# Identity and first tile on a second queue, tile 0 on its own keys, sample products between output products, expert 0's split partly in stage two

### What does this kernel compute?

```python
def mix_inputs(x, norm_g, w_in):            # q, k, v, u, vg from one projection, 1024 -> 1792
    z = rmsnorm(x, norm_g) @ w_in
    ...
def swa_prompt(q, k, v, sinks):             # blocks of 128; keys of the own and the previous block
    pad = ((0, 0), (1, 0), (0, 0), (0, 0), (0, 0))
    kk = jnp.concatenate([jnp.pad(kb, pad)[:, :-1], kb], axis=2)
    vv = jnp.concatenate([jnp.pad(vb, pad)[:, :-1], vb], axis=2)
    scores = jnp.einsum('bnqkgd,bnskd->bnkgqs', qb, kk) * (HEAD_DIM ** -0.5)
    mask = (diff >= 0) & (diff <= WINDOW) & (kpos >= 0)
    p = sink_softmax(scores, mask[None, :, None, None], ...)
    ...
def hier_moe(h, ...):                       # top group of 4, then the top 2 of its 8 experts
    for e in range(N_EXPERTS):
        hid = jax.nn.silu(t @ w_gate[e]) * (t @ w_up[e])
        y = y + combine[:, e:e + 1] * (hid @ w_down[e])
    ...
# layer:  x += [attention || gMLP] @ w_out ;  x += hier_moe(rmsnorm(x)) ;  y = rmsnorm(x)
```

### What does the change do?

- The identity, tile 0's rotation table and tile 0 of x are sent from ScalarE's queue at the start, and ScalarE runs one small activation ahead of its first wait. The other constants are one transfer, after the weights. The mask of the first tile, and two VectorE memsets, are gone. The orders of the first splits on ScalarE and VectorE change.
- Tile 0 takes scores, softmax, transposes and values over its own 128 keys alone.
- The sample rows' products with the cache stand, two or one at a time, between the chunks of an output half.
- Three of the four splits of expert 0's gate and up weights move from behind the router's table into stage two at tile 6 (`T_A`), on ScalarE and VectorE. Buffers change places for that: `wg_hi1`, `wg_hi2`, `y_t0` and `y_t1`.
- In the router's last chain, the ranks are read from PSUM directly, one operation of the second choice goes, and four columns of the table are made by ScalarE. `keep_busy(10)` (products that nobody reads) becomes `keep_busy(20)`. The gate weights' arithmetic stands ahead of the last split of expert 0.

```diff
 # constants: C_MF (2*P columns) removed, C_CS (T*HD columns) right behind the identity
+        def keys(t):
+            return P if isinstance(t, int) and t == 0 else 0
 # sync
-            sp.dma_start(x_t[:], rows(x_rows, 0)).then_inc(s_x, 16)
-            sp.dma_start(cst[:, 0:P], consts[:, 0:P]).then_inc(s_id, 16)
             for n in range(1, N_WI):
                 load_wi(n)
-                if n == 3:
-                    sp.dma_start(cst[:, C_TR:], consts[:, C_TR:]).then_inc(s_cst, 16)
-            sp.dma_start(cst[:, P:C_TR], consts[:, P:C_TR]).then_inc(s_small, 16)
+            sp.dma_start(cst[:, C_CS + HD:], consts[:, C_CS + HD:]).then_inc(s_small, 16)
 # tensor: scores, transposes and values of tile 0
-                        last = nc.tensor.matmul(psS[:, (2 * kv + c) * 256:(2 * kv + c + 1) * 256],
-                                                qT[rows_, 2 * g + c, :], kT[rows_, :],
+                        last = nc.tensor.matmul(psS[:, (2 * kv + c) * 256 + keys(t):(2 * kv + c + 1) * 256],
+                                                qT[rows_, 2 * g + c, :], kT[rows_, keys(t):],
...
+                    if keys(t):
+                        transposes(lambda j: s_t[g][:, 2 * b + j, P:2 * P], 2, psT[b]).then_inc(s_pTp, 1)
...
-                for k in range(2):
+                first = keys(t) // P
+                for k in range(first, 2):
 # tensor: sample products (each takes one sample row now)
+                elif (t, h) in ((3, 1), (5, 1)):
+                    for c in range(DC):
+                        last = out_chunks(t, h, (c,))
+                        (sample_scores if t == 3 else sample_values)(c)
+                    last.then_inc(s_op, 1)
...
-                if t == 3:
-                    sample_scores()
-                elif t == 5:
-                    sample_values()
+                out_half(t, 1)
+                if t == 5:
                     sample_out()
-                out_half(t, 1)
 # tensor: the router's table
-            keep_busy(10)
+            keep_busy(20)
...
             pe.wait_ge(s_rv, 6)
+            pe.wait_ge(s_tc, 1)
 # scalar
+            act.dma_start(cst[:, 0:C_CS + HD], consts[:, 0:C_CS + HD]).then_inc(s_id, 16)
+            act.dma_start(x_t[:], rows(x_rows, 0)).then_inc(s_x, 16)
+            act.wait_ge(pool_step, 1)
+            nc.scalar.activation(small[:, 4:5], small[:, 3:4], ACT.Copy)
...
+            x_hi(0)
             split(0)
-            x_hi(0)
             split(1)
...
                 square2(t)
+                if t == T_A:
+                    act.wait_ge(s_sp, 7)
+                    act.wait_ge(s_kvout, 5 * 16)
+                    for p in range(3):
+                        gate_up_hi(0, 0, p)
...
+            act.wait_ge(s_rv, 4)
+            for k in range(2):
+                one = one_e[:, k, T_A:T, :]
+                nc.scalar.activation(rhs_t[:, k, T_A:T, 0:NE], one, ACT.Copy, scale=cst[:, C_PR:C_PR + 1])
+                last = nc.scalar.activation(rhs_t[:, k, T_A:T, 2 * NE:3 * NE], one, ACT.Copy, scale=float(k + 1))
+            last.then_inc(s_tc, 1)
...
-            gate_up_hi(0, 0, 0)
             act.wait_ge(s_idx, 3)
-            gate_up_hi(0, 0, 1)
-            gate_up_hi(0, 0, 2)
             gate_up_hi(0, 0, 3)
 # vector
-            nc.vector.memset(kT[:], 0.0)
-            nc.vector.memset(v_t[:], 0.0)
...
-                    dve.wait_ge(s_cst, 16)
+                    dve.wait_ge(s_id, 16)
+                    split(4)
                 rope_q(t)
...
-                    split(4)
                     split(5)
+                    split(6)
+                    split(7)
                 rope_k(t)
...
-                    split(6)
-                    split(7)
                     set_up()
...
-            split(0)
             x_lo(0, 0)
             x_lo(0, 1)
+            split(0)
             split(1)
...
-                first_of(eq, a, b, 8, i2, oh)
+                step(stt(out=eq, in0=eq, scalar=-64.0, in1=numbers(a, b, 8), op0=ALU.mult, op1=ALU.add))
+                step(red(i2[:, t], eq, AX, ALU.min))
...
-                    step(cp(rank_s[:, 0:T_A].rearrange("p t e -> p (t e)"), psS[:, 0:T_A * NE]))
-                    rank_of(0, T_A)
+                    rank_of(0, T_A, psS)
...
 # vector, the end of stage2(6), behind h_rows(6)
+                elif t == T_A:
+                    for p in range(3):
+                        gate_up_lo(0, 0, p)
...
-            for p in range(N_PIECE):
-                gate_up_lo(0, 0, p)
-            g_lo(0)
-            gate_up_lo(1, 1, 0)
-            gate_up_lo(1, 1, 1)
             dve.wait_ge(s_sa, 5)
             gsum = c9[1]
...
             tt(w_of[:, 1, :], c9[8][:], hi[:], ALU.mult)
+            gate_up_lo(0, 0, 3)
+            g_lo(0)
+            gate_up_lo(1, 1, 0)
+            gate_up_lo(1, 1, 1)
```

More of the change, by code:

```diff
@@ L71 @@
 C_ID = 0
-C_MF = C_ID + P
-C_MR = C_MF + 2 * P
+C_CS = C_ID + P
+C_MR = C_CS + T * HD
 C_IO = C_MR + 2 * P
@@ L80 @@
 C_TILE = C_INV + T
-C_CS = C_TILE + T
-C_END = C_CS + T * HD
+C_END = C_TILE + T
 class Region:
@@ L139, in build @@
         r2 = Region(nc, base, 114688, 147456)
-        r3 = Region(nc, base, 147456, 212800)
+        r3 = Region(nc, base, 147456 + 8 * P, 212800)
         cst = r3.take("cst", [P, C_END], F32)
@@ L250, in build @@
         m_bf = s3b.take("m_bf", [P, T, NE], BF16)
-        rank_s = s3b.take("rank_s", [P, T, NE], F32)
+        s3b.at += 4 * T * NE
         tmp_e = s3b.take("tmp_e", [P, T, NE], F32)
@@ L279, in build @@
         xg += [Region(nc, base, at, at + 4 * D).take(f"xg{2 + n}", [P, D], F32) for n, at in enumerate([49152, 53248])]
-        y_t = [s4.take(f"y_t{b}", [P, D], F32) for b in range(2)]
-        wg_hi = [s3.take(f"wg_hi{b}", [P, 2, 2, FE], F32R) for b in range(2)]
+        wg_hi = [s3.take("wg_hi0", [P, 2, 2, FE], F32R)]
+        wg_hi += [s4.take(f"wg_hi{b}", [P, 2, 2, FE], F32R) for b in (1, 2)]
+        wg_hi.append(s3.take("wg_hi3", [P, 2, 2, FE], F32R))
         sg = s4.take("sg", [P, FE], F32)
@@ L308, in of_round, with own_pT @@
             return ap.rearrange("p (k r c) -> p r k c", k=NKV, r=2)[:, r]
+        def keys(t):
+            return P if isinstance(t, int) and t == 0 else 0
+        def own_pT(b):
+            return pT[:, 4 * b:4 * b + 4, :].rearrange("p (c k) q -> p k c q", k=2)[:, 1]
         def x1(t):
@@ L404, in build @@
         s_idx = sem("s_idx")
+        s_tc = sem("s_tc")
         s_wg = [sem(f"s_wg{n}") for n in range(4)]
@@ L850, in t_p @@
                         pe.wait_ge(s_pTa if b == 0 else s_pTv, 2 * t + 1)
-                    transposes(lambda j: s_t[g][:, 2 * b + j // 2, (j % 2) * P:(j % 2 + 1) * P], 4, psT[b])\
-                        .then_inc(s_pTp, 1)
+                    if keys(t):
+                        transposes(lambda j: s_t[g][:, 2 * b + j, P:2 * P], 2, psT[b]).then_inc(s_pTp, 1)
+                    else:
+                        transposes(lambda j: s_t[g][:, 2 * b + j // 2, (j % 2) * P:(j % 2 + 1) * P], 4, psT[b])\
+                            .then_inc(s_pTp, 1)
             def pv(t, g):
@@ L867, in pv @@
                         last = nc.tensor.matmul(psO[d, 2 * g * P:2 * (g + 1) * P].rearrange("p (c q) -> p c q", c=2),
-                                                v_t[:, k, d], p, start=(k == 0), stop=(k == 1), skip_group_check=True)
+                                                v_t[:, k, d], p, start=(k == first), stop=(k == 1), skip_group_check=True)
                 last.then_inc(s_pv, 1)
@@ L922, in _, with sample_scores @@
             stage1(T_P - 1)
[L925 to L928, removed]
+            def sample_scores(b):
+                if b == 0:
+                    pe.wait_ge(s_qT, T)
+                    pe.wait_ge(s_kT, T)
+                    pe.wait_ge(s_sm, 2 * T_P)
                 for g in range(NKV):
                     r = slice(g * HD, (g + 1) * HD)
[L931 to L934, removed]
+                    last = nc.tensor.matmul(psS[:, 512 * g + 4 * b:512 * g + 4 * b + 4], kcT[r, b, :], qT[r, :, b],
+                                            start=True, stop=True, skip_group_check=True)
+                if b == N_SAMPLE - 1:
+                    last.then_inc(s_sp, 1)
             def sample_rows():
@@ L946, in sample_weights, with sample_values @@
                     .then_inc(s_sp, 1)
[L948 to L958, removed]
+            def sample_values(b):
+                if b == 0:
+                    pe.wait_ge(s_sv, 8)
+                    pe.wait_ge(s_vc, 16)
+                    pe.wait_ge(s_v, T)
+                    nc.tensor.matmul(psO[:, 0:64], v_new[0:N_SAMPLE, :], d_s[:], start=True, stop=False, skip_group_check=True)
+                o = psO[:, 0:64].rearrange("p (g r) -> p g r", g=NKV)[:, :, 4 * b:4 * b + 4]
+                q = pT_s[:].rearrange("p (g r) -> p g r", g=NKV)[:, :, 4 * b:4 * b + 4]
```

(52 more changed lines are left out.)

21 lines of the change are left out of this document (6 added, 15 removed).

### Where does the old version spend its time?

One profiled execution on the slowest core, in us unless ns is written; L12 is line 12 of the kernel. 1 busy time (PEld: TensorE's weight loads), 2 busy tenths in 40 slices (PEclk: granted clock), 3 DMA queues, 4 the chain that ended last, 5 costly groups with the idle time before them and its releaser, 6 DMA issues.

```text
span 757.0 us, 11928 instructions
## 1 busy us (share of the span) xinstructions
PE 692.4 (91%) x3851; PEld 556.0 (73%) x3851; DVE 567.7 (75%) x878; ACT 449.2 (59%) x691; POOL 155.8 (21%) x154
## 2 busy tenths in 40 slices
PE   5899999999999999999987999999999999999700
PEld 3577778778778678888877788888888888888500
DVE  4845846747658895373676999999999999999757
ACT  6553463453455642131224888888888888888423
POOL 1010110100100101000003133333333333331343
PEclk9999999999999999999998999999999999999955
DMA  8960710110102626415259899999999999996557
GB/s 334 335 207 1 193 57 0 56 52 4 55 30 89 215 95 257 159 60 167 84 184 354 322 368 379 388 395 381 401 385 385 373 402 389 377 378 249 224 190 288
DMA packets 50489, 175.23 MB, mean 231 GB/s; under 512 B 12032, under 2 KB 16072, under 8 KB 42264
## 3 DMA queue, kind: packets, MB, share of 16 engines
q1 hardware_dynamic: 41240, 157.88, 56.0%
q0 software_dynamic: 9216, 16.93, 6.0%
HBM read 156.05 MB, written 35.37 MB: 253 GB/s over the span
## 4 chain that ended last, share of the span: by engine, by line
PE 86%; DVE 5%; DMA 3%; issue 3%; ACT 1%; POOL 1%; SPq 0%; POOLq 0%; DVEq 0%; ACTq 0%
PE psZ L1175 23%; PE psZ L806 21%; PE psZ L973 12%; PE psS L1202 12%; PE psT L737 7%; PE psO L867 2%; PE psS L841 2%; PE psO L780 1%; PE psO L737 1%; PE psG L876 1%; PE psG L1030 1%; PE psG L737 1%; PE psT L1016 1%; DMA wo_in<-w_out 1%; DVE x1a L2285 1%
## 5 line engine op out<-in xcount | busy, mean ns | idle before, releaser
L2175 DVE TENSOR_TENSOR wg_lo<-wg,wg_hi 128x1024 fp32r<-128x1024 f32 x128 | 150.6, 1218 | 3.0 <-ACT wg_hi L1289 2.7
L1289 ACT ACTIVATE wg_hi<-wg 128x1024 fp32r<-128x1024 f32 x128 | 128.8, 1062 | 6.6 <-DVE small L2150 3.9
L1175 PE MATMUL psZ<-wg_hi,xg_hi 128*128 128x512 f32 x256 | 103.2, 403 | 0.2 <-issue 0.2
L1175 PE MATMUL psZ<-wg_hi,xg_lo 128*128 128x512 f32 x256 | 100.8, 394 | 0.0
L1175 PE MATMUL psZ<-wg_lo,xg_hi 128*128 128x512 f32 x256 | 100.8, 394 | 0.0
L806 PE MATMUL psZ<-wi_hi,xT_hi 128*128 128x512 f32 (+1 forms) x256 | 97.0, 379 | 3.0 <-DVE wi_lo L1653 3.0
L2354 POOL DMA_INDIRECT y_d<-y_t,idx_dst x32 | 54.8, 1713 | 190.7 <-ACT y_t L1289 190.4
L806 PE MATMUL psZ<-wi_hi,xT_lo 128*128 128x512 f32 (+1 forms) x256 | 94.0, 367 | 0.0
L806 PE MATMUL psZ<-wi_lo,xT_hi 128*128 128x512 f32 (+1 forms) x256 | 93.9, 367 | 0.0
L2185 DVE TENSOR_TENSOR wd_lo<-wd,wd_hi 128x2048 fp32r<-128x2048 f32 x31 | 71.1, 2293 | 22.2 <-ACT wd_hi L1289 22.2
L2350 POOL DMA_INDIRECT xg<-h_d,idx_src x32 | 59.0, 1844 | 28.1 <-issue 16.3
(11 more groups left out here) (284 smaller groups left out, 1315.8 us busy)
## 6 DMA issues: line engine op xcount, KB each, us to landing
wg<-w_gate SPq DMA_DIRECT2D x32, 1024.0 KB, 9.5
wg<-w_up SPq DMA_DIRECT2D x32, 1024.0 KB, 14.7
wd<-w_down SPq DMA_DIRECT2D x32, 1024.0 KB, 9.9
x_t<-x_rows SPq DMA_DIRECT2D x9, 512.0 KB, 3.6
y_d<-wo_stage SPq DMA_DIRECT2D x1, 4608.0 KB
mix_d<-mix_t SPq DMA_DIRECT2D x9, 512.0 KB, 2.7
m_t<-mix_d SPq DMA_DIRECT2D x9, 512.0 KB, 3.8
h_d<-h_t SPq DMA_DIRECT2D x9, 512.0 KB, 3.2
```

The costliest lines, as they stand in the source:

```text
L1175: last = nc.tensor.matmul(psZ[z][:], a[:, c, :], w, start=(n == 0), stop=(n == 3 * DC - 1))
L1289: return nc.scalar.activation(out, in_, ACT.Copy)
L2175: tt(wg_lo[k][:, :, c, :], wg[k][:, :, c, :], wg_hi[p][:].bitcast(F32), ALU.subtract).then_inc(s_wgl, 1)
```

### How fast was the old version?

| what | value |
| --- | --- |
| median of three runs | 763.11 us (761.0 to 766.12) |
| profiled execution | 758.89 us, span 757.0 us |
| TensorE (PE) busy | 692.4 us, 91% |
| VectorE (DVE) busy | 567.7 us, 75% |
| ScalarE (ACT) busy | 449.2 us, 59% |
| PE busy, 0 to 10 us | 2.25 us |
| PE busy, 30 to 40 us | 6.71 us |
| PE busy, 380 to 400 us | 14.37 us |
| granted TensorE clock, 308 to 312 us | 0.78 of full speed |
| one VectorE split of a quarter of gate and up (wg_lo) | 1,218 ns |

### Did it help?

The kernel now needs 0.55% less time.

The changed kernel takes 758.05 us (median of 20 runs, 754.4 to 761.26); the kernel before took 762.08 us (20 runs, 757.49 to 766.12) beside it. The ratio is 0.9945, with a 95% interval of 0.9926 to 0.9965: 4.0 us or 0.55% less. The profiled execution after took 757.19 us, with a span of 755.5 us. The profiled execution before (758.89 us) lay 3.2 us under its own median and the one after only 0.9 us, so the two traces lie 1.5 us apart where the medians lie 4.0 us apart. Stretches are read from the traces, the whole from the ratios.

What follows compares the result with a forecast made beforehand. TensorE was taken to set the pace, busy 692.4 of 757.0 us. The terms -6 - 3 - 1.4 - 1.2 - 0.8 + 3.4 + 1.5 = -7.5 us gave 755.5 us, range 749 to 761.

Steps and rivals of the forecast that it cites:

- faster by over 1%: Whole kernel: one of three predicted outcomes, chance 0.50, against 0.44 for within 1% and 0.06 for slower by over 1%.
- Opening: Kernel start: identity and first tile on a second queue, splits about 3 us earlier, VectorE's last at about 30.5 us; -6 us.
- Tile 0 on its own keys: Tile 0's attention: without the empty previous block, scores, transposes and values halve; -3 us.
- Sample products: Four-column products, 3.48 us: spread out, they should not pull the clock to 0.78 in the next 4 us; -1.4 us.
- Router's last chain: Router's last chain: it loses about 1.2 us of VectorE work; -1.2 us.
- gate weights' arithmetic moved ahead: Gate weights' arithmetic: moving it ahead saves time; -0.8 us.
- Stall before the rank products: Ahead of choose_group: three splits of 1.22 us on VectorE make TensorE stall about 3.4 us; +3.4 us.
- the clock behind it: At that stall or the wait for the first gather: the clock falls; +1.5 us.

### Why the time fell by half of what was forecast

The forecast was 755.5 us against 763.11 us, a gain of 7.5 us made of seven terms; the kernel gained 4.0 us (762.08 to 758.05 us, ratio 0.9945), inside the range of 749 to 761 us. The direction was right and the size was half; the outcome held likeliest, faster by over 1%, did not come. The two traces show less: their terms, below, add up to 2.0 us, and the traces lie 1.5 us apart, as the profiled execution before was 3.2 us faster than its own median. Where the other 2 us of the medians lie, the traces do not show.

The main cause of the gain is the opening, in which tile 0 of x and the identity come over a second queue and the splits change order. With the opening alone undone the kernel took 761.74 us, a ratio of 0.9998 (0.9973 to 1.0022) to the kernel before. What tile 0, the sample products and the router win (4.9 us in the traces) is given back by two things at the border of stage two and the experts.

- **Opening, -6 us forecast, -3.1 us in the two traces.** This is the step that failed: VectorE's last split was put at about 30.5 us and ended at 33.54 us (36.63 us before). The forecast had the splits start about 3 us earlier and one of them fill idle time ahead of the rotation of q. The new order came as forecast: a split of 2.4 us stands in that idle time, and 1.2 us of the rotation of k moved behind the last splits. TensorE's first wait fell as meant, from 7.75 to 3.48 us. But the splits did not start earlier: VectorE's first split started at 9.55 us (before: 9.45 us), and the rotation of q, behind which the last splits stand, at 22.93 us (before: 23.22 us).

  Two things held them. ScalarE's first split, which releases VectorE's, started at 7.68 us after and at 7.57 us before: a table load of 1.28 us ahead of it is gone, but it now stands behind the high parts of tile 0 (to 7.34 us) and then waits for the first weight piece. That piece landed 6.0 us behind its issue, where it took 4.6 us before and 4.7 us with the opening undone; that tile 0 and the identity, 608 KB, now pass it over the second queue is read from the traces. Then, the split of a raw piece waits until the sample rows have been projected from it; three splits waited 1.48, 0.63 and 0.64 us for that, and 1.36, 0.62 and 0.62 us in the kernel before, which the forecast left out. With these waits taken away (the projection of the later pieces reading the high part) the last split ended at 32.17 us in one execution; as it ended anywhere from 32.57 to 34.44 us in five executions with them, their share is between 0.4 us, against the earliest of these, and 1.4 us, against the changed kernel's own trace.

  Another 0.84 us is one half split that took 2,114 ns, not 1,276 ns, while GpSimd masked another tensor; the rest is not divided further. The Trainium skill ("SBUF — State Buffer", section "Who interferes with whom") says that a VectorE instruction with two SBUF inputs contends with a GpSimd instruction that reads SBUF. The trace agrees: the half split that lost 0.84 us overlapped the mask, and the mask took 2.09 us, where it took 1.10 us in the kernel before, beside the rotation of k (one operation of which took 0.67 us there, not 0.23 us).
- **Tile 0 on its own keys, -3 us forecast, -2.1 us measured.** The products shrank, but not to half: 1.14 to 0.72 us for a round of scores, 1.09 to 0.66 us for transposes, 1.08 to 0.65 us for values.
- **Sample products, -1.4 us forecast, -1.1 us measured,** nearly all at the scores. The clock stayed at 1.00 from 300 to 312 us, as forecast, but the small products themselves grew dearer: spread out, every pair still costs 0.52 us between the large ones (a period of 1.21 us, of which 0.69 us are large products), 4.2 us for eight, where the block before took 3.48 us. In a block, but with the two key heads taken in turn, they took 1.95 us with no slow clock behind them.
- **Router's last chain, -1.2 us forecast, -1.4 us at the index; gate weights' arithmetic moved ahead, -0.8 us forecast, -0.4 us measured.** A wait of 0.82 us for VectorE ahead of expert 1 went, and one of 0.60 us for ScalarE took its place.
- **Stall before the rank products, +3.4 us forecast, +3.0 us measured, and the clock behind it, +1.5 us forecast, +1.3 us measured.** Three splits of 1.16 us stand ahead of the group choice on VectorE, TensorE waits 2.92 us, and the next 4 us run at a clock of 0.63. The idle ScalarE and VectorE time that the splits fill was not idle for the chain: VectorE is in order. With the splits back behind the router the wait was 0.66 us, and the kernel took 755.61 us (ratio 0.9907).
- **Not forecast: the first gather, +1.7 us.** The forecast took the shorter router chain as gained. But the weights of experts 1 and 2, 6 MB, enter the DMA engines only 1.9 us sooner than before, and the gather 3.3 us sooner, so it falls deeper into them: 6.9 us from issue to use, not 5.2 us. With the second of these loads sent only after the gather it took 3.6 us, and the kernel 755.88 us (ratio 0.9914).

In the traces the terms apart from the opening save 4.9 us (2.1 + 1.1 + 1.4 + 0.4, less rounding) and give back 6.0 us (3.0 + 1.3 + 1.7). With both give-backs undone the kernel took 751.75 us, a ratio of 0.9861 (0.9837 to 0.9886): what was lost by them is 0.84% or 6.4 us, give or take 2.4 us. That these two take back what the other parts win is shown by that run. Of the distance to the forecast the stall explains nothing, as it was forecast (4.9 us with its clock, 4.3 us measured). In the traces that distance is the opening (2.9 us), the gather (1.7 us) and tile 0 (0.9 us), the smaller terms nearly cancelling. The shares of the opening's shortfall are read from the traces, and only the wait for the sample rows was tried, in one execution.

### What carries over to other kernels?

Work moved into an engine's idle time holds up whatever stands behind it in program order, so ask whose input the next operations are, not how full the engine is. A shorter chain that ends in a small transfer pays only if no bulk transfer can be sent ahead of it: hold back the load that is not needed next. When one resource is freed earlier, list every other condition of the operation that is to move up; here tile 0 came earlier, but the first weight piece came later, and a raw piece had a second reader to wait for.

### What did the runs show of the hardware?

- Small products alternating between partitions 0 to 63 and 64 to 127 took 1.95 us for 32 instructions, and 3.48 us with one half first and then the other: 61 against 109 ns each. The Trainium skill ("TensorE: Matmul & The Clock Gate", section "Part 3: Packing small matmuls — row/col tiling") says that a weight load overlaps products in flight only when they use other row groups, which fits these two times; no run here separates weight loads from products, and each head also writes its own half of `psS`, so that the order changes where results go as well.
- A gather of 512 KB on GpSimd's queue took 6.9 us from issue to use behind the weight loads of another queue and 3.6 us with 3 MB of them held back.
- A two-input half split of VectorE that overlapped GpSimd's mask took 2,114 ns, and the others 1,276 ns. The mask took 2.09 us there and 1.26 us in the run with the early splits put back, where a half split took 2,120 ns: the split's loss is steady, the mask's is not.
- Executions of the same opening code differ by up to 1.9 us at its end (34.19 to 36.06 us), with the pace of TensorE's first large products. In the three that end at 34.19 to 34.51 us these took 0.39 to 0.47 us each; in the changed kernel's own trace (35.18 us) the first three took 0.62 to 0.77 us, and with the early splits put back (36.06 us) six took 0.63 to 0.74 us, at a granted clock of 0.50 from 12 to 14 us. The third split, which waits for the sample rows behind these products, started at 14.11 to 14.44, 15.09 and 15.99 us.
